# Next-tile transposes placed ahead of the kend transposes in the recurrence pass

## The diff under test

The loop over `xnorm_T` for the next tile, and the store of `hnT`, move from behind the two rounds of `kend` transposes to ahead of them. The first projections move into a function `fproj` that is called at the same place. The unused first `_pass_h`, an empty `_pass_c` and an unused counter are taken out.

```diff
@@ in _pass_h, in the loop over tiles
-            for h in range(4):
-                i = proj_fm(512 + h * 128)
...
+            fproj()
...
             for h in range(4):
                 S_.op("dve", "tensor_copy", ... kinvb ...)
                 S_.op("dve", "tensor_tensor", ... kend ...)
+            if nxt:
+                for j in range(4):
+                    xnorm_T(st + 1, j)
+                xnorm_spill(st + 1)
+
             for rnd in range(2):
                 for hh in range(2):
                     h = rnd * 2 + hh
                     for j in range(4):
                         S_.op("pe", "transpose", R=[("kend", h), "identb"], W=[TRB[rnd][1]], ...)
                 S_.op("act", "activation", R=[TRB[rnd][1]], W=[("kendT", rnd * 2), ("kendT", rnd * 2 + 1)], ...)
-
-            if nxt:
-                for j in range(4):
-                    xnorm_T(st + 1, j)
-                xnorm_spill(st + 1)
 
             def stage1(h):
```

More of the change, by code:

```diff
@@ L239, in build @@
     g.stages = stages
-    g.ndummy = sum(1 for s_ in stages if s_ == 'd') + 2 * sum(1 for s_ in stages if s_ == 'dd')
     nc = bass.Bass("TRN2", target_bir_lowering=False)
@@ L295, in build @@
             _pass_ab(g)
-        if "C" in stages:
-            _pass_c(g)
         S_.final_wait("sp")
@@ L301, in build @@
     return nc
[L304 to L361, removed]
-        for h in range(4):
[L363 to L388, removed]
-            for j in range(4):
[L390 to L415, removed]
-                i = proj_fm(512 + h * 128)
[L417 to L431, removed]
-                S_.op("dve", "tensor_scalar", R=["Ff"], W=["KK"], out=KK[:], in0=Ff[:], scalar1=-1.0, scalar2=1.0, op0=ALU.mult, op1=ALU.add)
-                S_.op("act", "activation", R=["Ff"], W=["LF"], out=LF[:], in_=Ff[:], func=AF.Ln)
-                S_.op("dve", "tensor_tensor_scan", R=["LF", "CST"], W=["CUM"],
-                      out=CUM[:], data0=CST[:, C_RST:C_RST + 512], data1=LF[:], initial=0.0, op0=ALU.mult, op1=ALU.add)
-                S_.op("act", "activation", R=["CUM"], W=["E1"], out=E1[:], in_=CUM[:], func=AF.Exp)
-                S_.op("act", "activation", R=["CUM"], W=["E2"], out=E2[:], in_=CUM[:], func=AF.Exp, scale=-1.0)
-                S_.op("dve", "tensor_tensor", R=[("QS", h), "E1"], W=["qdec"], out=qdec[:], in0=QS[:, h, :], in1=E1[:], op=ALU.mult)
-                S_.op("dve", "tensor_tensor", R=["KK", "E2"], W=["KINV"], out=KINV[:], in0=KK[:], in1=E2[:], op=ALU.mult)
-                S_.op("act", "activation", R=["KINV"], W=["kinvb"], out=kinvb[:], in_=KINV[:], func=AF.Copy)
-                cd_bc = bass.AP(E1, 63, [[512, 128], [64, 8], [0, 64]])
-                S_.op("dve", "tensor_tensor", R=["KINV", "E1"], W=["kend"],
-                      out=kend[:].rearrange("p (c t) -> p c t", t=64), in0=KINV[:].rearrange("p (c t) -> p c t", t=64), in1=cd_bc, op=ALU.mult)
-                for j in range(4):
-                    S_.op("pe", "transpose", R=["kend", "identb"], W=["ptr"], acc=True, sig=(j == 3),
-                          out=ptr[:, j * 128:(j + 1) * 128], in_=kend[:, j * 128:(j + 1) * 128], identity=identb[:])
-                S_.op("dve", "tensor_copy", R=["ptr"], W=["kendT"], out=kendT[:].rearrange("p c t -> p (c t)"), in_=ptr[:, 0:512])
-                for j in range(4):
-                    S_.op("pe", "matmul", R=["kinvb", "qdec"], W=["pa"], acc=True, sig=(j == 3),
-                          out=pa[:, j * 128:(j + 1) * 128], lhsT=kinvb[:, j * 128:(j + 1) * 128], rhs=qdec[:, j * 128:(j + 1) * 128], start=(j == 0), stop=(j == 3))
-                S_.op("dve", "tensor_tensor", R=["pa"] + [("m2b", r) for r in range(4)], W=["attm"],
-                      out=attm[:], in0=pa[:], in1=m2b[:].rearrange("p c t -> p (c t)"), op=ALU.mult)
-                for c in range(8):
-                    j = c // 2
-                    if c % 2 == 0:
-                        S_.op("pe", "matmul", R=[("Vt", j), "attm"], W=["po"], acc=True,
-                              out=po[:, j * 128:(j + 1) * 128], lhsT=Vt[:, j, h * 128:(h + 1) * 128], rhs=attm[:, j * 128:(j + 1) * 128], start=(c == 0), stop=False)
-                    S_.op("pe", "matmul", R=[("stB", h), "qdec"], W=["po"], acc=True, sig=(c == 7),
-                          out=po[:, c * 64:(c + 1) * 64], lhsT=stB[:, h, :], rhs=qdec[:, c * 64:(c + 1) * 64], start=False, stop=(c == 7))
-                    r0 = (c % 2) * 64
-                    S_.op("pe", "matmul", R=["kendT", ("Vt", j)], W=[("psb", h)], sig=True,
-                          out=psb[:, h, :], lhsT=kendT[r0:r0 + 64, j, :], rhs=Vt[r0:r0 + 64, j, h * 128:(h + 1) * 128], start=True, stop=True)
-                    S_.op("dve", "scalar_tensor_tensor", R=[("psb", h), "E1", ("stF", h)], W=[("stF", h)],
-                          out=stF[:, h, :], in0=stF[:, h, :], scalar=E1[:, c * 64 + 63:c * 64 + 64], in1=psb[:, h, :], op0=ALU.mult, op1=ALU.add)
-                    S_.op("act", "activation", R=[("stF", h)], W=[("stB", h)], out=stB[:, h, :], in_=stF[:, h, :], func=AF.Copy)
-                S_.op("act", "activation", R=["po"], W=["SQ"], out=SQ[:], in_=po[:], func=AF.Square)
-                S_.op("pe", "matmul", R=["onesb", "SQ"], W=["pss"], sig=True, out=pss[:], lhsT=onesb[:], rhs=SQ[:], start=True, stop=True)
-                S_.op("act", "activation", R=["pss", "CST"], W=["LNR"], out=LNR[:], in_=pss[:], func=AF.Ln, scale=1.0 / 128, bias=eps_ap)
-                S_.op("act", "activation", R=["LNR"], W=["Rr"], out=Rr[:], in_=LNR[:], func=AF.Exp, scale=-0.5)
-                S_.op("dve", "scalar_tensor_tensor", R=["po", "Rr", "CST"], W=["Y1"],
-                      out=Y1[:], in0=po[:], scalar=CST[:, C_HW + h:C_HW + h + 1], in1=Rr[:], op0=ALU.mult, op1=ALU.mult)
-                S_.op("dve", "tensor_tensor", R=["Y1", ("SG", h)], W=[("yh", h)], out=yh[:, h, :], in0=Y1[:], in1=SG[:, h, :], op=ALU.mult)
-            for j in range(4):
-                for dh in range(2):
-                    i = next_pp()
-                    for h in range(4):
-                        S_.op("pe", "matmul", R=[("yh", h), ("WOh", h)], W=[("pp", i)], acc=True, sig=(h == 3),
-                              out=pp[i][:], lhsT=yh[:, h, j * 128:(j + 1) * 128], rhs=WOh[:, h, dh * 512:(dh + 1) * 512], start=(h == 0), stop=(h == 3))
-                    S_.op("dve", "tensor_tensor", R=[("pp", i), ("xt", b, j)], W=[("xt", b, j)],
-                          out=xt[b][:, j, dh * 512:(dh + 1) * 512], in0=pp[i][:], in1=xt[b][:, j, dh * 512:(dh + 1) * 512], op=ALU.add)
-            S_.dma("sp", ("parto", b), R=xr(b), W=[("out", st)], out=g.part_v[st], in_=xt[b][:])
@@ L607, in proj_fm, with fproj @@
             return i
+        def fproj():
+            for h in range(4):
+                i = proj_fm(512 + h * 128)
+                S_.op("act", "activation", R=[PPT[i][1]], W=[("TH", h)], out=TH[:, h, :], in_=PPT[i][0][:], func=AF.Tanh, scale=0.5)
+            for h in range(4):
+                S_.op("dve", "tensor_scalar", R=[("TH", h), "lbA", "lbB"], W=[("TH", h)],
+                      out=TH[:, h, :], in0=TH[:, h, :], scalar1=lbA[:, h:h + 1], scalar2=lbB[:, h:h + 1], op0=ALU.mult, op1=ALU.add)
+                S_.op("dve", "tensor_scalar", R=[("TH", h)], W=[("KK", h)], out=KK[:, h, :], in0=TH[:, h, :], scalar1=-1.0, scalar2=1.0, op0=ALU.mult, op1=ALU.add)
         load_x(0)
@@ L618, in _pass_h @@
             nxt = st + 1 < NST
-            for h in range(4):
-                i = proj_fm(512 + h * 128)
-                S_.op("act", "activation", R=[PPT[i][1]], W=[("TH", h)], out=TH[:, h, :], in_=PPT[i][0][:], func=AF.Tanh, scale=0.5)
-            for h in range(4):
-                S_.op("dve", "tensor_scalar", R=[("TH", h), "lbA", "lbB"], W=[("TH", h)],
-                      out=TH[:, h, :], in0=TH[:, h, :], scalar1=lbA[:, h:h + 1], scalar2=lbB[:, h:h + 1], op0=ALU.mult, op1=ALU.add)
-                S_.op("dve", "tensor_scalar", R=[("TH", h)], W=[("KK", h)], out=KK[:, h, :], in0=TH[:, h, :], scalar1=-1.0, scalar2=1.0, op0=ALU.mult, op1=ALU.add)
+            fproj()
             for h in range(4):
@@ L1014, in _pass_ab @@
             _pass_c_inner(g, qT)
-def _pass_c(g):
-    pass
 def _pass_c_inner(g, qT):
```

## The computation

```python
# SEQ = 4096, D_MODEL = 1024, HGRN_WIDTH = 512: 4 heads of 128; HGRN_CHUNK = 64
hn = _rmsnorm(x, mix_norm_w[layer])
proj = hn @ w_in[layer]
...
f = lb + (1.0 - lb) * jax.nn.sigmoid(hf); hkey = 1.0 - f; hquery = jax.nn.silu(hq)
...
cum = jnp.cumsum(log_f, axis=3); last = cum[:, :, :, -1:]      # in chunks of 64
q_dec = q * jnp.exp(cum); k_inv = k * jnp.exp(-cum); k_end = k * jnp.exp(last - cum)
att = jnp.where(causal, jnp.einsum('bhnte,bhnse->bhnts', q_dec, k_inv), 0.0)
o_intra = jnp.einsum('bhnts,bhnsv->bhntv', att, v)
def step(state, xs):
    qd, ke, vc, dec = xs
    o = jnp.einsum('bhte,bhev->bhtv', qd, state)
    state = dec[..., None] * state + jnp.einsum('bhte,bhtv->bhev', ke, vc)
    return state, o
```

## Baseline

| what | value |
|---|---|
| time, median of 2 runs | 1790.18 us (1777.62 to 1802.74) |
| profiled execution: its own time | 1719.69 us |
| profiled execution: span of the slowest core | 1717.8 us |
| TensorE matmul busy | 1074.1 us (63%) |
| VectorE busy | 995.6 us (58%) |
| ScalarE busy | 721.4 us (42%) |
| chain that ended last | TensorE 39%, VectorE 20%, DMA 14%, ScalarE 14%, issue 11% |

### Profiler output for the unedited kernel

One profiled execution on the slowest core, in us unless ns is written; L12 is line 12 of the kernel. 1 busy time (PEld: TensorE's weight loads), 2 busy tenths in 40 slices (PEclk: granted clock), 3 DMA queues, 4 the chain that ended last, 5 costly groups with the idle time before them and its releaser, 6 DMA issues.

```text
span 1717.8 us, 20948 instructions; the slowest of 8 cores (1701.8 to 1717.8 us)
## 1 busy us (share of the span) xinstructions
PE 1074.1 (63%) x6008; PEld 519.2 (30%) x6008; DVE 995.6 (58%) x1558; ACT 721.4 (42%) x1365; POOL 139.3 (8%) x115
## 2 busy tenths in 40 slices
PE   0456566564647483831499999785784784782652
PEld 0223233232323232320144444341341441430221
DVE  2464656565646555462465645585784874863575
ACT  0243434343433433330133333665766756753332
POOL 0000000000000000000134434001002002001000
PEclk9977767686858595956699999875865955855886
DMA  7402111020202020105412120000000000003686
GB/s 235 146 26 67 56 49 62 35 76 25 98 25 98 25 99 25 49 1 172 134 44 86 44 87 13 19 1 16 10 1 22 5 1 25 1 1 106 223 289 244
DMA packets 34574, 117.81 MB, mean 69 GB/s; under 512 B 2464, under 2 KB 10656, under 8 KB 31392
## 3 DMA queue, kind: packets, MB, share of 16 engines
q1 hardware_dynamic: 34464, 116.48, 19.9%
HBM read 70.34 MB, written 46.14 MB: 68 GB/s over the span
## 4 chain that ended last, share of the span: by engine, by line
PE 39%; DVE 20%; DMA 14%; ACT 14%; issue 11%; DVEq 1%; ACTq 0%; SPq 0%; POOL 0%; POOLq 0%
PE ppa L155 13%; PE psc L155 5%; DVE stS L155 5%; PE pp L155 5%; PE pxy L155 4%; DMA xt<-x 3%; PE pU L155 3%; PE po L155 3%; DVE accXY L155 3%; ACT PT L155 3%; DMA out<-xt 3%; DMA wsta<-w_in 2%; DMA E<-w_in 2%; DVE junk L155 2%; PE pc L155 2%
## 5 line engine op out<-in xcount | busy, mean ns | idle before, releaser
L155 PE MATMUL ppa<-hnTa,WA 128*128 128x512 bf16 x1024 | 235.9, 384 | 57.0 <-DMA hnTa<-hnT_scr 57.0
L155 ACT ACTIVATE PT<-psc 128x1024 bf16<-128x1024 f32 (+1 forms) x192 | 179.3, 934 | 108.6 <-PE psc L155 94.1
L155 PE MATMUL pxy<-PT,VW 128*128 128x128 bf16 (+1 forms) x984 | 158.2, 293 | 55.7 <-DVE accXY L155 52.1
L155 DVE TENSOR_TENSOR PT<-PT,maskb 128x1024 bf16<-128x1024 bf16 (+1 forms) x192 | 124.0, 648 | 70.0 <-ACT PT L155 66.1
L155 PEld LDWEIGHTS ppa<-hnTa,WA 128*128 128x128 bf16 x1024 | 101.1, 99 | 181.4 <-issue 63.8
L155 DVE TENSOR_TENSOR accXY<-pxy,accXY 128x512 f32<-128x512 f32 x128 | 136.3, 1065 | 0.8
L155 PE MATMUL psc<-qT,kT 64*128 64x256 bf16 (+1 forms) x768 | 125.0, 409 | 12.6 <-DMA sg_scr<-sgt 3.8
L155 PEld LDWEIGHTS pxy<-PT,VW 128*128 128x128 bf16 x984 | 101.0, 119 | 87.8 <-issue 72.1
L155 POOL TENSOR_TENSOR qT<-T 128x512 bf16<-128x512 f32 x32 | 51.1, 1599 | 915.2 <-DVE T L155 915.2
L155 ACT ACT_TABLE_LOAD x20 | 25.7, 1283 | 232.2 <-PE ppa L155 73.3
L155 PE MATMUL pc<-WOa,qT 128*128 128x512 bf16 x256 | 71.0, 444 | 55.4 <-DVE zt L155 37.8
(11 more groups left out here) (138 smaller groups left out, 1948.3 us busy)
## 6 DMA issues: line engine op xcount, KB each, us to landing
xt<-x SPq DMA_DIRECT2D x8, 2048.0 KB, 9.0
out<-xt SPq DMA_DIRECT2D x8, 2048.0 KB, 7.3
zt<-out SPq DMA_DIRECT2D x8, 2048.0 KB, 9.2
out<-zt SPq DMA_DIRECT2D x8, 2048.0 KB, 7.8
hnT_scr<-hnT SPq DMA_DIRECT2D x8, 1024.0 KB, 3.9
wsta<-w_in SPq DMA_DIRECT2D x16, 512.0 KB, 4.5
hnTa<-hnT_scr SPq DMA_DIRECT2D x8, 1024.0 KB, 7.3
CUM<-w_in SPq DMA_DIRECT2D x4, 1024.0 KB, 6.6
```

What stands on the lines that cost most here:

```text
L155: fn = (lambda e, method=method, kw=kw: getattr(e, method)(**kw))
```

## Measured

Faster: a run takes 1.4% less time than it did.

The changed kernel takes 0.9864 of the time before, 95% interval [0.9841, 0.9888]: some 23 us of 1720 (19 to 27), faster, but by less than 2%. Its median is 1700.23 us over eleven runs. The two runs behind the 1790.18 us shown above both belong to a disturbed group (1776 to 1803 us) in which four of ten runs of the kernel before fell and which the ratio leaves out; the other six took 1717 to 1730 us, as the profiled execution did (1719.69 us).

The account below looks back on a forecast made before the run. VectorE's chain of each tile, with state updates waiting on TensorE's pkv matmuls, was taken to bound the kernel. Seven tiles at 3.0 us gave 21 us less, so 1769 us, range 1746 to 1792.

Parts of the forecast that it names:

- The sum: Ahead of each tile's first state update: update near 295.3, 3.0 us sooner; seven tiles, 21 us, 1.2% of the kernel.
- two small terms: Between the kendT copy and the first state update: 0.15 us to start, some 0.65 us for eight pkv matmuls.
- the level from which the 21 us were taken: Whole kernel's time before the change, 1790.18 us, from which the gain was taken to predict 1769 us.
- Room in the gaps: Ahead of kendT: 32 transposes and four hnT copies fit into idle gaps, TensorE 12.5 us per tile, ScalarE 8.59 us.
- The wait: VectorE idle 4.86 us up to attm; seven pkv matmuls had waited for the last hnT copy from their bank.
- The way to a slower kernel: Early transposes held on a bank until kend, four hnT copies ahead of kendT: 29 us more, 1819 us; slower 0.03.

## Review

### Why the mechanism was predicted and the time missed

The main cause of the measured gain: in each of seven tiles, the 32 transposes of the next tile no longer stand in TensorE's queue between kend and the first matmuls of `stage1`, on which VectorE's state updates wait. On the slowest core the first update starts 2.71 us after kend in place of 5.75 us, and 7 x 3.04 = 21.3 us of the measured 23 (19 to 27) are this. Over all eight cores it is 2.71 us in place of 5.71 us, 7 x 3.0 = 21.0 us, and their mean span falls by as much, from 1711.6 to 1690.6 us.

- **The sum was right.** It had said that the update would start some 2.7 us after kend (295.3 against 292.62), 3.0 us sooner, 7 x 3.0 = 21 us or 1.2%. Measured were 2.71, 3.04 and 21.3 us; the ratio of 0.9864 is 1.36%, and 1.2% lies in its interval. Its two small terms, 0.15 us from kendT to the pkv matmuls and 0.65 us for these, measured 0.15 and 0.61 us. A gain within 2% had been given a chance of 0.87. The eighth tile of the kernel before, which prepares no next one and updates 2.69 us after kend, could have confirmed the 2.7 us beforehand.
- **The step that failed is the level from which the 21 us were taken.** The prediction said "I predict 1769 us, from 1746 to 1792, since the two runs of before lie 25 us apart". It started at the median of two runs, 1790.18 us, though the profiled execution beside it had taken 1719.69 us, a gap of 70 us that it left unexplained. The level was 1720 us. From there the same 21 us give 1699 us; 1700.23 us were measured. The spread of two runs said nothing of it, and the range lay wholly above the measured time.
- **Room in the gaps: right.** It had expected the moved work to fit into TensorE's 12.5 us gap and ScalarE's 8.6 us gap. Three of four groups of transposes followed hn at once; the fourth waited 4.84 us for VectorE's copy of a V projection out of its bank, as it had allowed for, and all was over five microseconds before kendT needed ScalarE.
- **The wait was half rightly named.** It had pointed to the hnT copy that held a pkv bank. With the next tile's transposes left late but in other banks, the update came at 5.06 us in the mean of eight cores, against 5.71 us: that hold is some 0.65 us. With 32 transposes alone put back into TensorE's queue, results unread, it came at 5.09 us, against 2.71 us with the change: some 2.4 us are the queue. The sum did not suffer, as the change removes both. The Trainium skill, "PSUM — Partial Sum Buffer", section "Engine vs sequencer instructions", says that matmuls start and complete in program order; the trace agrees, with `pa` ready to run yet 3.42 us behind transposes that nobody needed.
- **The way to a slower kernel did not come.** It needed the hnT copies to be held until kend; with the change they end at 280.8 us, and kendT starts at 285.77.
- **Filling the gap is not what paid.** With the next tile's work moved between the `stage1` calls instead, the gap stayed empty (104.0 us of waiting for kend in the pass, 47.0 with the change), and the update came 2.70 us after kend, with 0.9893 [0.981, 0.9977] of the time before.
- **ScalarE's share is small.** Four copies put back on ScalarE alone left the first update at 2.75 us; they cost 4.4 us in seven tiles elsewhere, by delaying the copy of a state that the last of a head's updates overwrites.

### What to carry to other kernels

In a queue that is worked off in order, look for work with a far deadline that stands between the end of one chain's step and the start of its next; there it costs all of its length that the next step would not have waited anyway (here some 2.4 us of a block of 3.3 us, as TensorE waits 0.84 us for kendT there in any case), however idle the engine is on average. Any place off that stretch will do, so choose one where its banks and copies are free as well. And before a difference is subtracted, settle the level: a median of two runs that stands 4% above the profiled execution's own time is a question, not a base.

### What was not expected of the hardware

TensorE begins `stage1` at a lower clock after the change. In windows of the kernel before, from the end of the kend transposes to the first matmuls of `stage1` (the columns are busy time and count by engine, granted TensorE clock, DMA share and rate):

```profile
293.40:297.20 3.80, 3.39 (x36) 3.15 (x34) 0.00 (x0) 3.41 (x4) 0.00 (x0) 0.55 0.02 4
297.20:299.00 1.80, 1.10 (x16) 0.57 (x12) 1.30 (x3) 1.58 (x3) 0.00 (x0) 1.00 0.00 0
```

The same stretch of the changed kernel:

```profile
287.30:290.00 2.70, 1.83 (x19) 1.13 (x16) 1.06 (x3) 1.22 (x2) 0.00 (x0) 0.50 0.02 6
```

Before, the clock rose from half to the full 2.4 GHz while the last of 48 transposes ran, with nothing but transposes run since a gap of 12.69 us, and `stage1` began at full clock; after the change it begins at half (1.2 GHz). Four `pa` matmuls took 0.39 us before and 0.63 us after. What that costs can be estimated from the eight pkv matmuls ahead of the first update, 0.61 us after the change and 0.40 us at full clock in the kernel with the old order and other banks: some 0.2 us per tile, already within the 2.71 us. The Trainium skill, "TensorE: Matmul & The Clock Gate", section "Part 4: PE-mode transpose", says that the full clock does not engage for transposes. This case disagrees, and the measurement decides: with the old order and other banks, the first eight of the next tile's 32 transposes took 1.06 us and the last eight 0.61 us, at a granted clock of 0.50 (293.9 to 296.2 us) and 1.00 (296.4 to 297.0 us).

The seventh tile's output projection shows the clock on a longer stretch. In the kernel before:

```profile
689.60:697.60 8.00, 7.96 (x30) 3.40 (x31) 4.84 (x7) 0.00 (x0) 0.00 (x0) 0.80 0.00 0
```

And in the changed kernel:

```profile
669.40:678.70 9.30, 9.22 (x30) 3.74 (x31) 4.85 (x7) 0.00 (x0) 0.00 (x0) 0.68 0.00 0
```

The same 30 matmuls took 1.3 us longer at 0.68 than at 0.80. In the second tile it fell the other way (8.2 us at 0.76 after, 8.57 us at 0.72 before). Such differences are one reason not to read the gain from one core: on the slowest cores the last residual add of pass H starts 18.1 us sooner after the change (762.1 against 780.2), not 21.3, and core by core the difference goes from 13.6 to 27.2 us. In the mean of the eight cores it is 20.5 us (756.4 against 776.9), close to the 21.0 us by which the first updates of seven tiles come sooner. How much of the spread between cores is the clock was not shown.
